# A hybrid trunk step on one core: token-major residual, with the last pass of each down-projection block by block over all five tiles

## The chip, the cores and the metric

The kernel runs on one core of one Trainium2 chip. The metric is the device time of one execution in microseconds (us); the runs of the kernel before gave a median of 3246.24 us (3 runs, 3245.65 to 3249.65).

## What is computed

Two layers of a trunk over 512 prompt tokens and 64 sample tokens (8 sequences of 8), 1024 wide, all in fp32. Each layer is a gated feed-forward block, a mixer, a second feed-forward block, and each is followed by a layer norm of the sum with the residual:

```python
for layer in range(DEPTH):
    x = layer_norm(DN_ALPHA * x + 0.5 * swiglu(x, w_ffn_in[layer, 0], w_ffn_out[layer, 0]), ln_g[layer, 0], ln_b[layer, 0])
    if layer % 2 == 0:
        y, pool_state, gm_v = pool_gmlp_mixer(...)
    else:
        y, cmp_rows, slc_rows, win_buf = nsa_mixer(...)
    x = layer_norm(DN_ALPHA * x + y, ln_g[layer, 1], ln_b[layer, 1])
    x = layer_norm(DN_ALPHA * x + 0.5 * swiglu(x, w_ffn_in[layer, 1], w_ffn_out[layer, 1]), ln_g[layer, 2], ln_b[layer, 2])
```

swiglu has a hidden width of 2752: silu(gate) times up, then the down-projection. So there are four feed-forward blocks, called f0 to f3, an even mixer between f0 and f1, an odd mixer between f2 and f3, and six layer norms.

## The kernel before

**Layout.** The residual stands feature-major: yT holds 8 tiles of 128 features by 576 tokens (512 prompt and 64 sample). A norm is therefore over partitions: TensorE (PE) sums columns with a matrix of 1/1024 (L1810), spreads mean and reciprocal over all partitions with matmuls (L1822), and keeps itself busy in between with dummy products (keep_clock, L1816); VectorE (DVE) centres and scales (L1283, L1290), ScalarE (ACT) applies gain and bias (L928, L929).

**Products.** Large products are made of three fp32r products: each operand is split into a high and a low part, and hi x hi, hi x lo and lo x hi are added up in PSUM. The splits are x_hi and x_lo for the input of a block, h_hi and h_lo for its hidden values, and w_sp for weights. `split3` (L1795 is the matmul of its helper `split`) runs each product over two halves of 288 tokens, with a 128x128 block of weights stationary. The even in-projection, both out-projections and the gate columns of the odd in-projection are plain fp32 products, which the trace shows as two records per matmul.

**Stages.** SyncE (SP) loads weights in blocks of 1 MB into a ring of four slots (L544). ACT copies a block into the high half of w_sp (`high`, L843), GpSimd (POOL) subtracts to get the low half (`low`, L651), and PE multiplies. w_sp has two buffers, so the split of block n waits until block n - 2 is done on PE. A feed-forward block runs in two halves of the hidden width. Each half has 11 gate/up blocks of 96 matmuls (the very last one has 48), then 8 down blocks of 66 matmuls, each of which makes 128 output features for all tokens. Behind a gate/up block ACT takes silu (L882) and DVE makes the product and its two parts (L1246 to L1251). Behind a down block DVE adds into yT (L1209). On ACT, the silu of block j stands ahead of the high part of block j + 2.

**The mixers.** In the even mixer PE makes z in eight chunks (L1789 to L1795), then the V part for five token tiles (L1992), while DVE normalises each V tile (L1351 to L1359) and does one group of the pooling (L1335 to L1342) per tile. In the odd mixer PE makes q, then k and v (L2044), then the gate columns (L2064). After that POOL loads cmp_w2 (L727, L728) into a part of w_room, the room that w_sp uses too; PE waits for these loads (semaphore n_in) before the products of L2089, and ACT and POOL split w1 (L1005, L732).

## Time and profile before

| what | value |
|---|---|
| median of 3 runs | 3246.24 us (3245.65 to 3249.65) |
| span of the profiled execution | 3236.3 us |
| around the span, to the median | 9.9 us |
| PE busy | 3071.3 us (95%), 23756 matmul records |
| DVE, ACT, POOL busy | 1244.0, 971.0, 929.8 us |
| mean granted clock of TensorE | 0.973 |

The span runs from the first to the last instruction of one profiled execution; its own time, with what lies around the span, is not listed apart from the three runs. A granted clock of 1.00 is 2.4 GHz, 0.50 is 1.2 GHz. Matmuls are pipelined, so the mean duration of one record is longer than the distance between two; prices of matmuls are taken from stretches divided by their counts.

### The profile page before, as it was taken

The page shows a single profiled execution, that of the slowest core. Times are in us where ns is not written, and L with a number is a line of the kernel's source. Part 1 is how long each engine was busy: PE and PEld are TensorE (multiplying, and loading weights), DVE is VectorE, ACT ScalarE, POOL GpSimd, SP SyncE. Part 2 cuts the span into 40 slices and gives each one's busy share as a digit, 9 for nine tenths or more (in the row PEclk, how much of TensorE's full clock was granted, in tenths as well). Part 3 has the DMA queues.
Part 4 walks back from the last instruction along what each step waited for, and adds up shares of the span by engine and source line. Part 5 has one row for each costly group of instructions (what it writes and reads, how often), then busy time and mean ns, then how long its engine had stood idle before and what let it go on. Part 6 is the DMA issues. An engine that isn't in the chain of part 4 may idle for free.

```text
span 3236.3 us, 55753 instructions
## 1 busy us (share of the span) xinstructions
PE 3071.3 (95%) x23756; PEld 2809.4 (87%) x23756; DVE 1244.0 (38%) x2515; ACT 971.0 (30%) x1564; POOL 929.8 (29%) x487
## 2 busy tenths in 40 slices
PE   6999999899999999999999799999999988999997
PEld 6999997689999999999899547888878866899997
DVE  3111242431112512114202567777777752311125
ACT  1211120031112311112311554555555551321212
POOL 2333320024343243343432442111111110233331
PEclk9999999999999999999997799999999999999998
DMA  7223221122322232324224102555555572223320
GB/s 151 66 84 92 58 90 54 54 78 66 96 80 67 74 87 63 104 58 95 66 72 155 56 1 96 192 216 192 195 209 208 208 201 72 74 68 89 84 68 29
DMA packets 365906, 329.32 MB, mean 102 GB/s; under 512 B 60469, under 2 KB 345397, under 8 KB 347920
## 3 DMA queue, kind: packets, MB, share of 16 engines
q1 hardware_dynamic: 322264, 180.59, 20.2%
q0 software_dynamic: 21216, 139.89, 12.2%
q10 hardware_dynamic: 22240, 6.17, 0.9%
q8 instruction: 140, 2.29, 0.3%
q14 instruction: 46, 0.38, 0.0%
HBM read 320.39 MB, written 14.58 MB: 104 GB/s over the span
## 4 chain that ended last, share of the span: by engine, by line
PE 84%; DVE 7%; issue 3%; DMA 3%; ACT 2%; POOL 1%; DVEq 0%; POOLq 0%; ACTq 0%
PE psum L1795 57%; PE psum L2077 3%; PE psum L2044 3%; PE psum L2079 3%; PE psum L2078 3%; PE psum L2265 2%; DMA big<-in_cache_l_slc_kv,idx 2%; PE psum L2245 2%; PE psum L2157 1%; PE psum L2179 1%; DVE w_room L1565 1%; PE psum L2128 1%; PE psum L2307 1%; DVE ch_lo L1406 1%; PE psum L1789 1%
## 5 line engine op out<-in xcount | busy, mean ns | idle before, releaser
L651 POOL TENSOR_TENSOR w_sp<-ring,w_sp 128x2048 fp32r<-128x2048 f32 (+2 forms) x162 | 678.4, 4188 | 1335.5 <-ACT w_sp L843 1055.6
L1795 PE MATMUL psum<-x_hi,w_sp 128*128 128x288 f32 x5888 | 1027.1, 297 | 30.8 <-POOL w_sp L651 15.9
L1795 PEld LDWEIGHTS psum<-x_hi,w_sp 128*128 128x128 f32 x5888 | 868.5, 190 | 38.4 <-ACT x_hi L928 11.0
L1795 PE MATMUL psum<-x_lo,w_sp 128*128 128x288 f32 x2944 | 621.5, 296 | 0.0
L1795 PE MATMUL psum<-h_hi,w_sp 128*128 128x288 f32 (+1 forms) x2816 | 502.0, 298 | 0.0
L1795 PEld LDWEIGHTS psum<-x_lo,w_sp 128*128 128x128 f32 x2944 | 472.1, 189 | 0.0
L1795 PEld LDWEIGHTS psum<-h_hi,w_sp 128*128 128x128 f32 (+1 forms) x2816 | 416.5, 188 | 10.5 <-issue 10.1
L843 ACT ACTIVATE w_sp<-ring 128x2048 fp32r<-128x2048 f32 (+1 forms) x162 | 275.5, 1701 | 445.4 <-PE psum L1795 406.7
L1246 DVE TENSOR_TENSOR h_hi<-act_tmp,psum 128x576 f32 (+1 forms) x88 | 66.4, 754 | 870.4 <-ACT act_tmp L882 870.4
L2077 PE MATMUL psum<-ch_hi,w_hi 128*128 128x256 f32 (+1 forms) x1056 | 322.8, 306 | 6.1 <-DVE ch_lo L1406 6.1
L882 ACT ACTIVATE act_tmp<-psum 128x576 f32<-128x576 f32 x88 | 57.3, 651 | 861.3 <-PE psum L1795 861.3
L2078 PE MATMUL psum<-ch_lo,w_hi 128*128 128x256 f32 (+1 forms) x1056 | 304.4, 288 | 0.0
L2079 PE MATMUL psum<-ch_hi,w_lo 128*128 128x256 f32 (+1 forms) x1056 | 304.3, 288 | 0.0
L1795 PE MATMUL psum<-h_lo,w_sp 128*128 128x288 f32 (+1 forms) x1408 | 301.1, 296 | 0.0
L1209 DVE SCALAR_TENSOR_TENSOR yT<-yT,psum 128x576 f32<-128x576 f32 (+1 forms) x80 | 60.3, 754 | 492.0 <-PE psum L1795 492.0
L2077 PEld LDWEIGHTS psum<-ch_hi,w_hi 128*128 128x128 f32 x1056 | 207.6, 197 | 24.1 <-issue 9.3
L1795 PEld LDWEIGHTS psum<-h_lo,w_sp 128*128 128x128 f32 (+1 forms) x1408 | 226.4, 188 | 0.0
L972 ACT ACTIVATE ch_hi<-w_room 128x512 fp32r<-128x512 f32 (+1 forms) x264 | 163.6, 621 | 159.2 <-DVE w_room L1565 136.8
L2078 PEld LDWEIGHTS psum<-ch_lo,w_hi 128*128 128x128 f32 x1056 | 207.8, 197 | 0.2
L2079 PEld LDWEIGHTS psum<-ch_hi,w_lo 128*128 128x128 f32 x1056 | 208.0, 197 | 0.0
L1565 DVE STREAM_TRANSPOSE w_room<-ring 128x512 f32<-128x512 f32 x256 | 180.4, 705 | 10.8 <-PE psum L2079 4.3
L1406 DVE TENSOR_TENSOR ch_lo<-w_room,ch_hi 128x512 fp32r<-128x512 f32 (+1 forms) x264 | 175.6, 666 | 3.3 <-ACT ch_hi L972 3.3
(276 smaller groups left out, 3402.1 us busy)
## 6 DMA issues: line engine op xcount, KB each, us to landing
ring<-in_w_ffn_in SPq DMA_DIRECT2D x168, 512.0 KB
ring<-in_w_ffn_out SPq DMA_DIRECT2D x32, 640.0 KB
ring<-in_w_ffn_out SPq DMA_DIRECT2D x32, 384.0 KB
ring<-in_w_ffn_out SPq DMA_DIRECT2D x32, 320.0 KB
extras<-in_cache_l_win_kv SPq DMA_DIRECT2D x8, 1024.0 KB, 6.4
out<-in_cache_l_win_kv SPq DMA_DIRECT2D x1, 8064.0 KB
ring<-in_w_in_even SPq DMA_DIRECT2D x6, 1024.0 KB
ring<-in_w_in_odd SPq DMA_DIRECT2D x6, 1024.0 KB
```

The source lines that it names most:

```text
L651: pool.tensor_tensor(w_sp[:, u % 2, 1, 0:w], ring[:, slot, 0:w], w_sp[:, u % 2, 0, 0:w].bitcast(F32), ALU.subtract).then_inc(lo_ready, 1)
L843: act.activation(w_sp[:, U % 2, 0, 0:w], ring[:, slot, 0:w], ACT.Copy).then_inc(hi_ready, 1)
L972: act.activation(ch_hi[:, u, :, 0:n], ch_raw[:, u, :, 0:n], ACT.Copy).then_inc(ch_high, 1)
L1246: dve.tensor_tensor(hh, gate, up, ALU.mult)
L1406: dve.tensor_tensor(ch_lo[:, u, :, 0:n], ch_raw[:, u, :, 0:n], ch_hi[:, u, :, 0:n].bitcast(F32), ALU.subtract)\
L1565: dve.transpose(ch_raw[:, pl].rearrange("p k (t c) -> p t k c", t=2), chunk_pairs[G % 2][:, :, c0:c0 + 256].rearrange("p t (k c) -> p t k ...
L1795: last = pe.matmul(out[:, c], lhsT, rhs[:, c * TH:(c + 1) * TH], start=start, stop=stop)
L2044: last = pe.matmul(psum[:, o0 * 512 + i * 256:o0 * 512 + (i + 1) * 256], xs[:, k, t0:t0 + P], ws[:, k, :], start=k == 0 and j == 0, stop=k ...
L2077: pe.matmul(out, w1_hi[:, v, r, 2 * pl + dh, :], hi, start=pl + dh + r == 0, stop=False)
L2078: pe.matmul(out, w1_hi[:, v, r, 2 * pl + dh, :], lo, start=False, stop=False)
L2079: last = pe.matmul(out, w1_lo[:, v, r, 2 * pl + dh, :], hi, start=False, stop=pl + dh + r == 5)
L2245: last = pe.transpose(bank(gp)[:, p * P:(p + 1) * P], key_slots[c % NKEY][:, p * ROW + gp * P:p * ROW + (gp + 1) * P], ident)
```

## The change

**Token-major residual.** yT is replaced by yr: four prompt tiles of 128 tokens and a sample tile of 64, each with its 1024 features in a row. The norm is done per tile on DVE (`main`): add the last half, bn_stats per half, aggregate, centre and multiply by the gain, multiply by the reciprocal root and add the bias; ACT takes the root. Gain and bias are now rows that SP spreads over all partitions (`gain_bias`), in place of the loads of lng and lnb. The PE sums, spreads and dummy products go. PE turns each normalised tile into PSUM (`turn_tile`, 8 transposes), ACT copies it to x_hi (`x_high`) and DVE subtracts to get x_lo (`x_low`). The tiles come in the order 0, 1, 2, 4, 3.

**Down-projection.** `tile_rows` has the hidden values stationary and 512 columns of weights moving: for a half p of the output features, DN = 3 blocks of up to 4 rows of 128 (2048, 2048 and 1536 columns), each over all five tiles. The sample tile takes its high and low parts as one stationary of 128. In the second half of the last pass the last block stands apart, tile by tile, with the transposes of tiles 0, 1 and 2 between.

**Lead.** The first two gate/up blocks of each feed-forward block, and the first two blocks of both in-projections, are run together (`lead`): the first 288 tokens for both, then the others, with the transposes of tiles 4 and 3 between.

**Mixers.** The even in-projection and the gate columns become three fp32r products with weights split by ACT and POOL; the gates come out feature-major and are turned back by PE (semaphores g_rows, gt_ready), and ODD_SPLIT, which counts the split blocks that POOL and ACT wait for, goes from 10 to 11. The out-projections go tile by tile like the down-projections, in plain fp32. The 16 loads of ptc move from ACT's queue to SP's, between the loads of f1 and f2.

The core of the diff:

```diff
-ODD_SPLIT = 10
...
+ODD_SPLIT = 11
...
+            def gain_bias(ln):
+                for src, dst in ((ln_g, gain), (ln_b, bias)):
+                    sp.dma_start(dst, src[ln // 3, ln % 3:ln % 3 + 1].broadcast_to([P, DM])).then_inc(gb_in, 16)
...
+            for q in range(4):
+                for i in range(4):
+                    sp.dma_start(ptc[q * 32 + i * 8:q * 32 + (i + 1) * 8, :],
+                                 page_table.rearrange("(o b) (t i) -> i o (b t)", o=1, i=4)[i].broadcast_to([8, 8 * DB]))\
+                        .then_inc(ptc_in, 16)
...
+            def x_high(x, i):
+                b = x * (TT + 1) + ORDER.index(i)
+                act.wait_ge(xt_psum, b + 1)
+                xs = x_hi[:, :, tok(i)].rearrange("p (a k) t -> p a k t", a=2)
+                for a in range(2) if i == 3 else [slice(0, 2)]:
+                    ins = act.activation(xs[:, a], turned(i)[:, a], ACT.Copy)
+                ins.then_inc(xh_ready, 1)
...
-            for q in range(4):
-                for i in range(4):
-                    act.dma_start(ptc[q * 32 + i * 8:q * 32 + (i + 1) * 8, :],
-                                  page_table.rearrange("(o b) (t i) -> i o (b t)", o=1, i=4)[i].broadcast_to([8, 8 * DB]))\
-                        .then_inc(ptc_in, 16)
+            x_high(0, 4)
+            x_high(0, 3)
...
+            def norm(ln, x, eps, after=None, early=False):
+                def root(i):
+                    act.wait_ge(var_ready, ln * (TT + 1) + ORDER.index(i) + 1)
+                    n = rows(i)
+                    act.activation(nrm[0:n, i, 2:3], nrm[0:n, i, 1:2], ACT.Sqrt, bias=eps[0:n]).then_inc(std_ready, 1)
+                if early:
+                    high_lead(after, 0)
+                    high_lead(after, 1)
+                root(0)
+                root(1)
                 if after is not None:
-                    high_next(0)
-                act.wait_ge(var_ready, ln + 1)
-                act.activation(tok[:, 2, :], tok[:, 2, :], ACT.Sqrt).then_inc(std_ready, 1)
+                    x_high(x, 0)
+                root(2)
                 if after is not None:
-                    high_next(1)
-                if ln == 1:
-                    act.wait_ge(out_done, 3 * 16)
-                for m in range(DK):
-                    act.wait_ge(norm_ready, b + m + 1)
-                    g, c = lng[:, ln, m:m + 1], lnb[:, ln, m:m + 1]
-                    if after is not None:
-                        act.activation(x_hi[:, m, :], yT[:, m, :], ACT.Identity, bias=c, scale=g).then_inc(x_high, 1)
-                    act.activation(yT[:, m, :], yT[:, m, :], ACT.Identity, bias=c, scale=g)\
-                        .then_inc(x_ready if after is None else x_full, 1)
+                    x_high(x, 1)
+                if after is not None and not early:
+                    high_lead(after, 0)
+                root(4)
+                if after is not None:
+                    x_high(x, 2)
+                    if not early:
+                        high_lead(after, 1)
...
+            high_odd(10)
             act.wait_ge(q_ready, 13)
-            act.activation(gates[:, 0:TT, :], bank(0, TT * 48).rearrange("p (i n) -> p i n", i=TT), ACT.Sigmoid)
-            act.activation(gates[0:TS, TT, :], bank(0)[0:TS, TT * 48:(TT + 1) * 48], ACT.Sigmoid).then_inc(q_free, 1)
+            act.activation(hv(gate_rows[0:48]), halves(0)[0:48], ACT.Sigmoid).then_inc(g_rows, 1)
+            act.wait_ge(gt_ready, 1)
+            act.activation(gates[:, 0:TT, :], bank(2, TT * 48).rearrange("p (i n) -> p i n", i=TT), ACT.Copy)
+            act.activation(gates[0:TS, TT, :], bank(2)[0:TS, TT * 48:(TT + 1) * 48], ACT.Copy).then_inc(q_free, 1)
...
+                def main(i):
+                    n = rows(i)
+                    tile_stats(name, c, 1, i, scale, ORDER)
+                    dve.bn_aggr(nrm[0:n, i, 0:2], nstat[0:n, i, :, :]).then_inc(var_ready, 1)
+                    dve.wait_ge(var_ready, ln * (TT + 1) + ORDER.index(i) + 1)
+                    step(dve.scalar_tensor_tensor(res(i), res(i), nrm[0:n, i, 0:1], gain[0:n], ALU.subtract, ALU.mult))
+                    dve.wait_ge(std_ready, ln * (TT + 1) + ORDER.index(i) + 1)
+                    step(dve.reciprocal(nrm[0:n, i, 3:4], nrm[0:n, i, 2:3]))
+                    dve.scalar_tensor_tensor(res(i), res(i), nrm[0:n, i, 3:4], bias[0:n], ALU.mult, ALU.add)\
+                        .then_inc(z_norm, 1)
+                dve.wait_ge(gb_in, 2 * 16 * (ln + 1))
+                for at, i in enumerate(ORDER):
+                    main(i)
+                    if x is not None and at > 0:
+                        x_low(x, ORDER[at - 1])
+                if x is not None:
+                    x_low(x, ORDER[TT])
...
-                def keep_clock(n):
-                    for i in range(n):
-                        pe.matmul(bank(3, P), ident, ident, start=True, stop=True)
...
+            def turn_tile(x, i):
+                b = x * (TT + 1)
+                if x == 0:
+                    pe.wait_ge(x_in[i], 16)
+                else:
+                    pe.wait_ge(z_norm, (x - 1) * (TT + 1) + ORDER.index(i) + 1)
+                if i == 2:
+                    pe.wait_ge(xl_ready, b + 1)
+                elif i == TT:
+                    pe.wait_ge(xl_ready, b + 2)
+                elif i == 3:
+                    pe.wait_ge(xl_ready, b + 3)
+                for k in range(DK):
+                    last = pe.transpose(turned(i)[:, k // 4, k % 4, :], res(i)[:, k * P:(k + 1) * P], ident[0:rows(i), 0:rows(i)])
+                last.then_inc(xt_psum, 1)
...
+            def lead(F, x, each=None, freed=0):
+                b = x * (TT + 1)
+                for c in range(2):
+                    cols = slice(c * TH, (c + 1) * TH)
+                    if c == 1:
+                        pe.wait_ge(xh_ready, b + 5)
+                        pe.wait_ge(xl_ready, b + 4)
+                    else:
+                        pe.wait_ge(xh_ready, b + 3)
+                        pe.wait_ge(xl_ready, b + 2)
+                    for u in range(2):
+                        hi, lo = by_two(F + u)
+                        pe.wait_ge(hi_ready, F + u + 1)
+                        if c == 0 and u == 1:
+                            pe.wait_ge(tile_free, freed)
+                            pe.wait_ge(xl_ready, b + 3)
+                        if c == 1 and u == 1:
+                            pe.wait_ge(xl_ready, b + 5)
+                        for o in range(2):
+                            for k in range(DK):
+                                pe.matmul(halves(2 * u + o)[:, c], hi[:, k, o, :], x_hi[:, k, cols], start=k == 0, stop=False)
+                        pe.wait_ge(lo_ready, F + u + 1)
+                        for o in range(2):
+                            for k in range(DK):
+                                pe.matmul(halves(2 * u + o)[:, c], lo[:, k, o, :], x_hi[:, k, cols], start=False, stop=False)
+                        if c == 0:
+                            turn_tile(x, TT if u == 0 else 3)
...
+                    def tile_rows(p, u, i):
...
+                            a, first, end = h_hi[0:n, k, tok(i)], k == 0, k == FH - 1
+                            if i < TT:
+                                pe.matmul(out, a, hi[0:n, kk, :], start=first, stop=False)
+                                pe.matmul(out, a, lo[0:n, kk, :], start=False, stop=False)
+                                last = pe.matmul(out, h_lo[0:n, k, tok(i)], hi[0:n, kk, :], start=False, stop=end)
+                            else:
+                                if not first:
+                                    pe.matmul(out[0:TS], a, lo[0:n, kk, :], start=False, stop=False)
+                                last = pe.matmul(out, h_sp[0:n, k, :], hi[0:n, kk, :], start=first, stop=end)
+                                if first:
+                                    pe.matmul(out[0:TS], a, lo[0:n, kk, :], start=False, stop=False)
+                        return last
...
+                F, x = F0 + FB, x + 1
+                for i in ORDER:
+                    last = tile_rows(1, 1, i)
+                last.then_inc(blk_done, 1)
+                pe.wait_ge(lo_ready, F)
+                for i in (0, 1, 2):
+                    tile_rows(1, 2, i).then_inc(tile_sum, 1)
+                tile_rows(1, 2, TT).then_inc(tile_sum, 1)
+                if after:
+                    turn_tile(x, 0)
+                tile_rows(1, 2, 3).then_inc(blk_done, 1)
+                if after:
+                    turn_tile(x, 1)
+                if after:
+                    turn_tile(x, 2)
...
+            def out_projection(name, n0, src, x):
+                D = DOWN_OF[name]
+                def projected(p, u, i):
+                    n = n0 + 2 * p + u
+                    v = ring[:, n % RING, :].rearrange("p (k n) -> p k n", k=4)
+                    for kk in range(4):
+                        k = u * 4 + kk
+                        last = pe.matmul(tile_bank(i, p)[0:rows(i)], src[:, k, tok(i)], v[:, kk, :], start=k == 0, stop=k == DK - 1)
+                    return last
...
-            n = n0 + 10
-            v = ring[:, n % RING, 0:DK * 48].rearrange("p (k n) -> p k n", k=DK)
-            pe.wait_ge(ring_full[n % RING], full_at(n))
+            F = F0 + 10
+            hi, lo = [w_sp[:, F % 2, d, 0:DK * 48].rearrange("p (k n) -> p k n", k=DK) for d in range(2)]
+            pe.wait_ge(lo_ready, F + 1)
             pe.wait_ge(kv_sb, 5)
-            for i, (t0, m) in enumerate(TILES):
-                for k in range(DK):
-                    last = pe.matmul(bank(0)[0:m, i * 48:(i + 1) * 48], yT[:, k, t0:t0 + m], v[:, k, :],
-                                     start=k == 0, stop=k == DK - 1)
...
+            pe.wait_ge(g_rows, 1)
+            for i, (t0, n) in enumerate(TILES):
+                last = pe.transpose(bank(2)[0:n, i * 48:(i + 1) * 48], gate_rows[0:48, t0:t0 + n], ident[0:48, 0:48])
+            last.then_inc(gt_ready, 1)
```

On PE, between the last products of f1 and the first of f2. Before, with cst, stat and tok the norm's operands:

```order
L1810 MATMUL psum<-cst,stat 128x1 [waits sums_ready,consts_in]
L1810 MATMUL psum<-cst,stat 128x1 x4
L1810 MATMUL psum<-cst,stat 128x1 [waits sums_ready]
L1810 MATMUL psum<-cst,stat 128x1 x4
L1822 MATMUL psum<-cst,tok 128x128 [waits tok_mean]
L1822 MATMUL psum<-cst,tok 128x128 x3
L1822 MATMUL psum<-cst,tok 128x64
L1816 MATMUL psum<-cst 128x128 x10
L1822 MATMUL psum<-cst,tok 128x128 [waits tok_rstd]
L1822 MATMUL psum<-cst,tok 128x128 x3
L1822 MATMUL psum<-cst,tok 128x64
L1816 MATMUL psum<-cst 128x128 x14
```

These twelve rows are all that stands between the two blocks. With the change, from the last three products of the last tile on (h_both holds the hidden values, yr the residual):

```order
L1894 MATMUL psum<-w_sp,h_both 128x512
L1895 MATMUL psum<-w_sp,h_both 128x512
L1896 MATMUL psum<-w_sp,h_both 128x512
L1808 MATMUL psum<-cst,yr 128x128 [waits z_norm]
L1808 MATMUL psum<-cst,yr 128x128 x7
L1808 MATMUL psum<-cst,yr 128x128 [waits xl_ready,z_norm]
L1808 MATMUL psum<-cst,yr 128x128 x7
L1832 MATMUL psum<-x_hi,w_sp 128x288 [waits hi_ready,xl_ready,xh_ready]
L1832 MATMUL psum<-x_hi,w_sp 128x288 x15
L1836 MATMUL psum<-x_hi,w_sp 128x288 [waits lo_ready]
L1836 MATMUL psum<-x_hi,w_sp 128x288 x15
L1808 MATMUL psum<-cst,yr 128x64 [waits xl_ready,z_norm]
```

The norm's matmuls are gone, and in their place stand the transposes, each behind the normalised tile (z_norm), and the lead, behind x_hi and x_lo (xh_ready, xl_ready).

On ACT at the same place, behind the split of f1's last block (L848 is now `high`, L874 `x_high`, L908 the root, with nrm its operand):

```order
L848 ACTIVATE w_sp<-ring 128x1536 [waits blk_done,ring_full1]
L908 ACT_TABLE_LOAD
L908 ACTIVATE nrm<-nrm,cst 128x1 [waits var_ready] x2
L874 ACTIVATE x_hi<-psum 128x8x128 [waits xt_psum]
L908 ACTIVATE nrm<-nrm,cst 128x1 [waits var_ready]
L874 ACTIVATE x_hi<-psum 128x8x128 [waits xt_psum]
L848 ACTIVATE w_sp<-ring 128x2048 [waits blk_done,ring_full2]
L908 ACTIVATE nrm<-nrm,cst 64x1 [waits var_ready]
L874 ACTIVATE x_hi<-psum 128x8x128 [waits xt_psum]
L848 ACTIVATE w_sp<-ring 128x2048 [waits blk_done,ring_full3]
L908 ACTIVATE nrm<-nrm,cst 128x1 [waits var_ready]
L874 ACTIVATE x_hi<-psum 128x8x64 [waits xt_psum]
```

The high parts of f2's first two blocks stand behind the second and the third tile's x_hi, and the root of the 64-row sample tile stands ahead of the third tile's.

On ACT at the gates of the odd mixer, before and with the change (L1005 and L1012 split w1, L964 and L968 copy k):

```order
L964 ACTIVATE big<-psum 128x576 [waits q_ready] x2
L966 ACT_TABLE_LOAD
L966 ACTIVATE big<-psum 128x192 [waits q_ready]
L967 ACTIVATE big<-psum 64x48
L1005 ACTIVATE w_hi<-ring 128x2048 [waits w1_in0,blk_done]
L1005 ACTIVATE w_hi<-ring 128x2048 [waits w1_in1]
L972 ACTIVATE ch_hi<-w_room 128x8x32 [waits ch_turned] x8
```

```order
L968 ACTIVATE big<-psum 128x576 [waits q_ready] x2
L848 ACTIVATE w_sp<-ring 128x384 [waits blk_done,ring_full2]
L971 ACT_TABLE_LOAD
L971 ACTIVATE stat<-psum 48x576 [waits q_ready]
L973 ACTIVATE big<-psum 128x192 [waits gt_ready]
L974 ACTIVATE big<-psum 64x48
L1012 ACTIVATE w_hi<-ring 128x2048 [waits w1_in0,blk_done]
L1012 ACTIVATE w_hi<-ring 128x2048 [waits w1_in1]
L979 ACTIVATE ch_hi<-w_room 128x8x32 [waits ch_turned] x8
```

A split of the gate weights, the wait for the turned gate rows (gt_ready) and two copies now stand ahead of the splits of w1.

## Rows read from the trace of the kernel before

**Rows 1.** The page, the chain that ended last, share of the span by line.

```profile
PE psum L1795 57%; PE psum L2077 3%; PE psum L2044 3%; PE psum L2079 3%; PE psum L2078 3%; PE psum L2265 2%; DMA big<-in_cache_l_slc_kv,idx 2%; PE psum L2245 2%; PE psum L2157 1%; PE psum L2179 1%; DVE w_room L1565 1%; PE psum L2128 1%; PE psum L2307 1%; DVE ch_lo L1406 1%; PE psum L1789 1%
```

**Rows 2.** The same chain in order of time: start us, us, what.

```profile
66.36 396.24 PE psum L1795 x2928
...
603.03 15.77 PE psum L1795 x64
...
699.64 406.40 PE psum L1795 x3024
...
1136.96 406.37 PE psum L1795 x3024
...
1605.23 13.04 PE psum L1795 x96
...
1633.89 14.63 PE psum L2044 x120
...
2696.22 17.96 PE psum L1795 x64
...
2794.94 406.36 PE psum L1795 x3024
```

**Rows 3.** Timeline of the start: start us, us, engine, line, operation, count [idle before].

```profile
5.47 16.83 ACTq L836 DMA_DIRECT2D lnb<-in_ln_b  x1
...
33.40 24.10 ACTq L870 DMA_DIRECT2D ptc<-in_page_table  x15
...
57.67 0.43 PE L1795 MATMUL psum<-x_hi,w_sp 128*128 128x288 f32 x2
58.83 0.65 ACT L882 ACTIVATE act_tmp<-psum 128x576 f32<-128x576 f32 x1
...
61.35 9.98 POOL L651 TENSOR_TENSOR w_sp<-ring,w_sp 128x2048 fp32r<-128x2048 f32 x2 [24.14 <-ACT w_sp L843]
```

**Rows 4.** Windows, L1795 alone: us, PE busy (count), PEld, granted clock, DMA, GB/s.

```profile
66.40:72.30 5.90, 5.90 (x25) 5.90 (x26) 0.50 0.66 178
72.60:78.50 5.90, 5.90 (x47) 5.90 (x46) 1.00 0.65 174
```

**Rows 5.** Timeline of the even mixer, the V part.

```profile
548.07 34.84 PE L1992 MATMUL psum<-ring,yT 128*128 128x256 f32 x160
...
555.18 0.70 DVE L1351 BATCH_NORM_STATS2 x_room<-psum 128x6 f32<-128x512 f32 x1 [5.63 <-PE psum L1992]
555.92 0.18 DVE L1352 BATCH_NORM_AGGREGATE x_room<-x_room 128x2 f32<-128x6 f32 x1
...
559.98 0.69 DVE L1338 SCALAR_TENSOR_TENSOR x_room<-x_room,big 128x512 f32<-128x512 f32 x1
...
589.45 0.68 DVE L1359 TENSOR_TENSOR big<-big,x_room 64x512 f32<-64x512 f32 x1
```

**Rows 6.** Timeline of the start of f2, its first block done.

```profile
1136.13 0.65 ACT L882 ACTIVATE act_tmp<-psum 128x576 f32<-128x576 f32 x1 [3.62 <-PE psum L1795]
1136.68 1.91 ACT L843 ACTIVATE w_sp<-ring 128x2048 fp32r<-128x2048 f32 x1
...
1138.66 5.02 POOL L651 TENSOR_TENSOR w_sp<-ring,w_sp 128x2048 fp32r<-128x2048 f32 x1 [1.84 <-ACT w_sp L843]
```

**Rows 7.** Timelines of PE, POOL and DVE at the gates of the odd mixer.

```profile
1736.21 10.95 PE L2064 MATMUL psum<-ring,yT 128*128 128x48 f32 x80 [0.31 <-PE psum L2044]
1750.82 13.81 PE L2089 MATMUL psum<-act_tmp,ring 128*128 128x1 f32 x64 [3.65 <-DMA act_tmp<-in_cmp_w]
...
1739.28 1.12 POOL L727 DMA_DIRECT2D w_room<-in_cmp_w  x2
...
1751.30 4.81 POOL L732 TENSOR_TENSOR w_lo<-ring,w_hi 128x2048 fp32r<-128x2048 f32 x1 [10.13 <-ACT w_hi L1005]
...
1751.65 5.74 DVE L1406 TENSOR_TENSOR ch_lo<-w_room,ch_hi 128x256 fp32r<-128x256 f32 x4
```

**Rows 8.** Timeline of the end, the last copy.

```profile
3231.52 1.22 DVE L1781 COPY big<-psum 64x1024 f32<-64x1024 f32 x1 [1.07 <-DMA out<-big]
```

More of the change, by code:

```diff
@@ L74, in constants @@
     parts["ident"] = np.eye(P)
-    parts["mean"] = np.full((P, P), 1.0 / DM)
+    parts["eps"] = np.tile(np.array([[EPS, 4 * EPS]]), (P, 1))
     parts["tri"] = (p <= np.arange(P)[None, :]) * 1.0
@@ L934, in _ @@
-            norm(0, before=0)
-            act.wait_ge(loc_in, 7 * 16)
+            norm(0, 1, four, after="even")
+            high_even(2)
+            high_even(3)
             for h in range(NG):
```

857 lines of the change are left out of this document (386 added, 471 removed).

## The prediction

> **What bounds the kernel now.** I read the chain that ended last first, by line: L1795 alone, the split matmul helper on TensorE (PE), holds 57% of the span, and the next ones are matmuls too [rows 1]. Then the same chain in order of time, which cuts the span into stretches [rows 2]. Each of the four feed-forward blocks (f0 to f3) shows as one unbroken run of 406.4 us, or 396.2 us for f0, whose first matmuls are not in it. 406.4/3024 is 134.4 ns for a 288-column fp32r matmul. f1 ends at 1106.04 and f2 at 1543.33, so one period is 437.3 us; its 3120 matmuls (2064 gate/up, 1056 down) are 419.3 us, and the gap between two blocks costs only 18.0 us. So TensorE's instructions set the end, and a gap is worth what its neighbours leave open. The timelines of the start, a gap, the two mixers and the end give the rest [rows 3, 5 to 8], the windows at the low clock the price of idling [rows 4]. The profiled span is 3236.3 us; the median of the runs is 3246.24, so 9.9 us lie around the span, which I leave as they are. The sum is made on the span and the median moved by it.
>
> **The price that decides: a 512-column fp32r matmul.** Each of the 1056 down matmuls of a block becomes part of 616 matmuls with 512 moving columns. The columns rise from 1056 x 288 = 304k to 315k, so all depends on the surplus over one column per cycle. No row has this shape. The 288-column form has 14.4 ns of surplus (134.4 against 288/2.4 = 120.0), the 256-column form 15.2 (14.63 us/120 = 121.9 against 106.7) [rows 2]. Two rows whose columns take as long as 512 at full clock (213.3 ns) show nearly none: the plain fp32 records of 256 columns, two cycles a column, at 34.84/160 = 217.8 ns [rows 5], and the 288-column fp32r form at the low clock, 25 in 5.9 us, 236 to 240 ns, which is 288/1.2 [rows 4]. Bounds: 216 below, and above 134.4 x 512/288 = 239 if the price goes by columns. I take 217, as the last two rows are nearest in length. The Trainium skill, TensorE: Matmul & The Clock Gate, section "Back-to-back issue gap", gives N/2.4 + 2.5, an estimate of 215.8 ns for 512 columns; for 288 it would give 122.5 where the row has 134.4, so the row decides there. By that rule the sum would be 3 us lower.
>
> **The change part by part.**
> *Start, -12.* Before, ACT is held by issuing the scattered loads of lnb until 22.3 and of ptc from 33.4 to 57.5, so that the first silu runs at 58.83, the third block is split on POOL at 61.35 and its matmuls start at 66.36 [rows 2, 3]. Now lnb and lng are gone and ptc's 24 us go out on SP, between f1 and f2; SP runs four ring slots ahead there, some three blocks of 96 x 134.4 ns = 12.9 us, which covers them. The opening lead (192 matmuls, 25.8 us) can start at 24 at the latest (22.3 plus one split of 1.9), at 17 if x is turned as it lands; I take 18.5, with 3 for a low clock at first, 2 for transposes and waits, and the wait behind the lead (below, 5.4): the third block's matmuls at 55 instead of 66.4.
> *Down-projections, -28.* 1056 x 134.4 = 141.9 becomes 616 x 217 = 133.7: 8.2 a block, 32.9 in four. In the second half the last gate/up block has 48 matmuls, 6.45 us, but silu, split and the low part of the next block, now 2048 wide, take 7.5 [rows 6]: 1.2 a block, 4.8 back. Adds into yr are hidden behind the matmuls of the next tile.
> *Gaps, +10.* Take T0 as the first tile's sum of the last pass; 33 wide matmuls, 7.1 us, follow on PE. DVE then needs per tile an add (0.69), bn_stats (0.70), two small steps (0.18 each), two 1024-wide passes (1.22 each) and 0.2 of hand-overs: 4.4 us [rows 5, 8]; x_low is 1.22 more. Third tile normalised: 3 x 4.4 + 1.2 = T0 + 14.4. The lead needs that tile's x_hi, and in ACT's order the root of the sample tile stands ahead of it, which waits for a second x_low, two adds and the statistics on DVE: T0 + 18.3; one copy (1.0, between 0.65 for 576 columns and 1.91 for 2048 [rows 6]) and the lead starts at T0 + 19.4. PE has idled 10 us but for three transposes, so I charge 25 matmuls at the low clock (25 x 0.106 = 2.6), 1.7 for two more transposes: the lead ends at T0 + 49.5, 16.6 beyond the 7.1 and its own 25.8. Then comes a wait which the kernel did not have: both halves of w_sp come free only as the lead ends, 2.15 us apart, and the next block needs silu, split and low part. That chain took 7.55 us (1136.13 to 1143.68) under a running block [rows 6]; now 5.4 are open, plus 1.5 for a clock that may fall. 23.5 against 18.0: +5.5 for f1 to f2. From f2 into the odd mixer: 42.4 + 6.6 (split and low part) + 2.0 clock + 25.8 = 76.8 to the end of the q blocks, against 1618.27 - 1543.33 = 74.9: +1.9. Even mixer: its in-projection falls from plain fp32 to three fp32r products, but V now arrives in one pass and DVE's tail of 34.9 us (555.18 to 590.13) no longer overlaps it [rows 5]: 42.4 + 8.6 + 25.8 + 3 (small transposes) + 15.6 (first V tile) + 34.9 = 130.3 from f0's end, against 590.13 - 462.60 = 127.5: +2.8. What PE saves there becomes DVE's wait.
> *Out-projections, -9.* 80 plain fp32 matmuls of 512 columns, by columns of the 256 row 0.871 each: 69.7 us instead of about 64 (four times the 15.77 row). But DVE normalises each tile under 7 us of the next one, so the lead (27.5 with its transposes) follows after 2.7 of transposes: 69.7 + 2.7 + 27.5 + 5.4 + 0.7 = 106, and the rest of f1 takes 1872 x 134.4 ns + 133.7 + 1.2 = 386.5. That is 492.5 against 1106.04 - 603.03 = 503.0; less the 8.2 - 1.2 already counted, -3.5. The odd one has 3201.30 - 2696.22 = 505.1: -5.6.
> *Gate rows, +14.* Before, the gate matmuls (10.95 us) run while PE would wait anyway for POOL's loads of cmp_w2, which start at 1739.28 and let PE go at 1750.82 [rows 7]. Now the gates use w_sp, whose room those loads overwrite, so POOL waits for them: 48 x 134.4 = 6.45, 1742.7, plus 1.1 and 10.4 of loading: 1754.2. After the 13.8 us of L2089 come five transposes (1.0), two ACT copies (0.5), and only then ACT's splits of w1 (3.8), which before lay in that wait; then POOL's low part (4.8), and DVE's ch_lo, which in the row took 5.74 for four because it stood still until POOL was done. The phases start at 1778.6 instead of 1764.6. Bounds: +3.4 if all but the loads hides, +17 with a slower clock.
> *End, -14.* Before 35.0 us after f3. Now four tiles of 4.4 and one of 5.1 are 22.7 after T0, 15.6 after PE's end, and 5.4 for the last copies out (3.6 behind the last copy now [rows 8], 2 more for five together): 21.
>
> Sum: -12 - 28.1 + 10.2 - 9.1 + 14 - 14 = -39: 3246.2 - 39 = **3207 us**.
>
> **Rivals.** (1) The wide matmul keeps the constant surplus of 14.4: 228 ns. For it: both fp32r rows at full clock. 2464 x 11 ns = 27, V 1.3: 3235. (2) It goes by columns, 239 ns: 2464 x 22 + 2.6 = 57 more: 3264, slower. For it: 134.4/288 and 121.9/256 differ by 2% only; against it the row at the low clock. It decides from 232 ns on, where the 39 us are gone. (3) The clock. From 58.1 to 66.36 PE idled 8.3 us [rows 2, 3], and to 72.3 its matmuls ran at 0.50 [rows 4]; the keep_clock matmuls that bridged the gaps are gone. If the low level held through all six leads, 3 x 17.6 + 3 x 20.3 = 114 more: 3321. Against it: 25 dense matmuls brought the clock back. The same page of the Trainium skill ("Part 4" and "Why this matters for your kernels") says that transposes do not count as work for the clock and that idle gaps between bursts throttle it; the trace agrees on the gap (0.50 after 8.3 us), no row parts the transposes. By it each gap costs the 2.6 charged. (4) The gate rows hide: +3.4 instead of +14: 3196. That the change does not do what it says is excluded by the order of instructions above.
>
> **How the numbers follow.** Forecast 0.57, rivals (1) 0.21, (2) 0.08, (3) 0.05, (4) 0.09. The forecast's own terms (start 49 to 61, gaps 3 us each, end 4) give 3190 to 3225. Range 3186 to 3240: it takes in the forecast, (1) and (4) and leaves out (2) and (3). 0.2%, about 6.5 us, is what a measurement here can tell from no change. Faster: 0.57 + 0.21 + 0.09, less 0.02 for sums of bad ends: 0.85; same 0.03; slower 0.08 + 0.05, of which 0.01 falls in the middle: 0.12.
>
> **What would show it.** Right: matmuls of 512 columns about 217 ns apart; PE idle about 10 us ahead of each lead at 0.50, and 5 us behind it, ended by POOL; the cmp_w2 loads after the gates and ACT's w1 splits after L2089; DVE last in the even mixer; 21 us after f3. Wrong: a spacing of 228 or more, low clock beyond the lead's first quarter, or ACT splitting w1 before L2089.

## The result and the profile after

The changed kernel takes **3230.31 us** (median of 4 runs, 3226.44 to 3233.0) against 3247.86 for the kernel before beside it (4 runs): a ratio of 0.9947, 95% interval 0.9933 to 0.9960, so 13 to 22 us faster. The forecast was 39 us faster, at 3207; the direction and the range hold, the size does not. The range holds only because it was drawn to take in rival 1 at 3235; the forecast's own terms ended at 3225.

The profiled execution spans 3230.0 us, 1.85 us less than its time. The one of before that the prediction used spans 3236.3, at the low end of that kernel's own scatter (15 runs beside later experiments gave 3236.11 to 3254.34), so the two profiles differ by 6.3 us only. A second profile of the kernel before (first experiment) is therefore set beside it: 3241.4 at a time of 3243.21. Only 1.8 us lie around a span, so most of the 9.9 us that the table of before puts there is scatter between executions. Each stretch runs from the first matmul of a feed-forward block's third weight block to the same place in the next; in the first profile of before these places are 66.36 and 12.9 us (96 matmuls) behind the starts of f1, f2 and f3 [rows 2].

| stretch, us | before | before, again | change | against the first | forecast |
|---|---|---|---|---|---|
| start to f0 | 66.4 | 66.4 | 51.7 | -14.7 | -12 |
| f0 to f1 | 646.2 | 646.8 | 646.4 | +0.2 | -7.7 |
| f1 to f2 | 437.3 | 440.3 | 442.8 | +5.5 | -1.5 |
| f2 to f3 | 1658.0 | 1659.5 | 1672.1 | +14.1 | +3.3 |
| f3 to the end | 428.4 | 428.4 | 417.1 | -11.4 | -21 |
| span | 3236.3 | 3241.4 | 3230.0 | -6.3 | -38.9 |

The start won what was forecast; each stretch with a down-projection in it came out 7 to 11 us worse. The places themselves, with the wait ahead of each (timeline of TensorE after: start us, us, operation [idle before, and what ended it]); they answer to [rows 2, 3]:

```profile
51.67 0.61 PE L1776 MATMUL psum<-x_hi,w_sp 128*128 128x288 f32 x1 [5.29 <-POOL w_sp L676]
...
698.02 0.61 PE L1776 MATMUL psum<-x_hi,w_sp 128*128 128x288 f32 x1 [6.70 <-POOL w_sp L676]
...
1140.79 0.61 PE L1776 MATMUL psum<-x_hi,w_sp 128*128 128x288 f32 x1 [5.30 <-POOL w_sp L676]
...
2812.93 0.61 PE L1776 MATMUL psum<-x_hi,w_sp 128*128 128x288 f32 x1 [5.29 <-POOL w_sp L676]
```

The wait behind the lead that the prediction spoke of is there, 5.3 us (6.7 behind an out-projection, at f1), ended by POOL's low part. Next the two down passes of f1, first in the kernel before (windows, line L1795 alone: us, PE busy (count), PEld, granted clock, DMA share, GB/s; the windows take in a neighbour or two besides the 528 matmuls):

```profile
827.70:898.05 70.35, 70.35 (x530) 70.35 (x529) 1.00 0.33 92
1032.60:1106.05 73.45, 73.43 (x529) 70.70 (x528) 1.00 0.34 95
```

and after, the matmuls that read h_both alone (a DVE column is added); the second window takes in eight transposes (0.84 us) between the last two tiles:

```profile
815.90:885.87 69.97, 69.95 (x308) 56.48 (x308) 1.58 (x3) 1.00 0.28 76
1021.60:1096.65 75.05, 74.21 (x308) 55.03 (x308) 1.22 (x3) 1.00 0.34 80
```

Half as many matmuls take the same time: 70.0 / 308 = 227 ns each, not 217. The gap behind f1, the lead and the wait behind it (windows, all of TensorE; columns PE, PEld, DVE, ACT, POOL, clock, DMA, GB/s):

```profile
1096.65:1106.40 9.75, 2.96 (x16) 2.32 (x16) 9.41 (x13) 4.22 (x6) 4.50 (x1) 0.66 0.00 0
1106.40:1135.50 29.10, 29.05 (x208) 28.59 (x208) 12.70 (x15) 7.15 (x8) 5.19 (x2) 0.94 0.27 73
1135.50:1140.75 5.25, 0.00 (x0) 0.00 (x0) 5.12 (x6) 2.68 (x3) 4.83 (x2) 0.68 0.00 0
```

DVE is busy for 9.41 of the 9.75 us in which TensorE turns two tiles (2.96) and waits. Within the lead the low clock covers the head only, 0.52 in its first 3.85 us, then 1.00; it falls again in the wait behind it (0.68). The gates (timelines of TensorE, POOL, ACT and DVE), which answer to [rows 7]; the last row, of L2118, is the first product with w1, where the odd mixer's phases start:

```profile
1730.40 0.43 PE L1776 MATMUL psum<-x_hi,w_sp 128*48 128x288 f32 x2 [0.31 <-PE psum L2087]
...
1736.46 0.42 PE L1776 MATMUL psum<-x_hi,w_sp 128*48 128x288 f32 x2
...
1737.27 1.12 POOL L735 DMA_DIRECT2D w_room<-in_cmp_w  x2 [3.79 <-PEq L2109]
...
1744.34 13.81 PE L2130 MATMUL psum<-act_tmp,ring 128*128 128x1 f32 x64 [7.46 <-DMA act_tmp<-in_cmp_w]
1758.09 0.74 PE L2135 MATMUL psum<-cst,stat 48*128 48x48 f32 x5
...
1759.18 3.70 ACT L1012 ACTIVATE w_hi<-ring 128x2048 fp32r<-128x2048 f32 x2
...
1763.32 5.73 DVE L1397 TENSOR_TENSOR ch_lo<-w_room,ch_hi 128x256 fp32r<-128x256 f32 x4
...
1768.30 0.45 PE L2118 MATMUL psum<-ch_hi,w_hi 128*128 128x128 f32 x1 [9.48 <-DVE ch_lo L1397]
```

The rest of the odd mixer, from there to its out-projection, runs from 1764.49 to 2696.22 in the kernel before [rows 2] and from 1768.30 to 2705.04 here (the first row is from the timeline of TensorE before, the second from the chain that ended last, after):

```profile
1764.49 0.45 PE L2077 MATMUL psum<-ch_hi,w_hi 128*128 128x128 f32 x1
```

```profile
2705.04 58.79 PE psum L1950 x128
```

That is 931.7 and 936.7 us. This stretch scatters: the second profile of the kernel before has 935.9, and the experiments below, none of which edits it, have 933.0 to 946.6.

The even mixer's mixing matmuls, which wait for DVE's last V tile as forecast [rows 5]:

```profile
577.91 0.58 PE L2041 MATMUL psum<-extras,big 128*128 128x128 f32 x1 [23.40 <-DVE big L1350]
```

and the last tile's last pass at the end, where [rows 8] had a copy; TensorE ended at 3209.79, 20.2 us ahead of the span's end:

```profile
3222.48 1.28 DVE L1249 SCALAR_TENSOR_TENSOR yr<-yr,nrm,extras 128x1024 f32<-128x1024 f32 x1
```

### The profile page after: what moved, and what is told of

Read it like the earlier page. It is cut to its first block and busy times, and to the rows that moved or that the text cites. A ratio compares the mean times of both kernels' runs of the same rounds, so it can differ in the third digit from the quotient of the medians.

```text
span 3230.0 us, 49575 instructions
## 1 busy us (share of the span) xinstructions
PE 3011.7 (93%) x21525; PEld 2600.1 (80%) x21525; DVE 1201.4 (37%) x2596; ACT 912.7 (28%) x1480; POOL 948.3 (29%) x478
## 5 line engine op out<-in xcount | busy, mean ns | idle before, releaser
L676 POOL TENSOR_TENSOR w_sp<-ring,w_sp 128x2048 fp32r<-128x2048 f32 (+2 forms) x153 | 696.6, 4554 | 1404.6 <-ACT w_sp L848 1404.6
L1776 PE MATMUL psum<-x_hi,w_sp 128*128 128x288 f32 x5408 | 951.0, 298 | 38.5 <-POOL w_sp L676 36.1
L1776 PEld LDWEIGHTS psum<-x_hi,w_sp 128*128 128x128 f32 x5408 | 803.4, 190 | 41.6 <-POOL w_sp L676 37.5
L1776 PE MATMUL psum<-x_lo,w_sp 128*128 128x288 f32 (+1 forms) x2704 | 582.7, 297 | 0.0
L1776 PEld LDWEIGHTS psum<-x_lo,w_sp 128*128 128x128 f32 (+1 forms) x2704 | 439.1, 190 | 0.2
L848 ACT ACTIVATE w_sp<-ring 128x2048 fp32r<-128x2048 f32 (+2 forms) x153 | 280.7, 1835 | 554.4 <-PE psum L1900 409.5
L1272 DVE TENSOR_TENSOR h_both<-act_tmp,psum 128x576 fp32r<-128x576 f32 x88 | 66.3, 753 | 869.6 <-ACT act_tmp L892 869.4
L2118 PE MATMUL psum<-ch_hi,w_hi 128*128 128x256 f32 (+1 forms) x1056 | 322.0, 305 | 15.5 <-DVE ch_lo L1397 15.5
L1894 PE MATMUL psum<-w_sp,h_both 128*128 128x512 f32 (+1 forms) x704 | 281.1, 399 | 4.4 <-POOL w_sp L676 4.4
L1895 PE MATMUL psum<-w_sp,h_both 128*128 128x512 f32 (+1 forms) x704 | 274.6, 390 | 0.0
L1896 PE MATMUL psum<-w_sp,h_both 128*128 128x512 f32 (+1 forms) x704 | 274.0, 389 | 0.0
L2118 PEld LDWEIGHTS psum<-ch_hi,w_hi 128*128 128x128 f32 x1056 | 206.5, 196 | 33.7 <-issue 18.9
L1894 PEld LDWEIGHTS psum<-w_sp,h_both 128*128 128x128 f32 (+1 forms) x704 | 132.0, 187 | 51.5 <-issue 20.6
L1896 PEld LDWEIGHTS psum<-w_sp,h_both 128*128 128x128 f32 (+1 forms) x704 | 132.1, 188 | 28.2
```

The costliest lines, as they stand in the source:

```text
L676: pool.tensor_tensor(w_sp[:, F % 2, 1, 0:w], ring[:, n % RING, 0:w], w_sp[:, F % 2, 0, 0:w].bitcast(F32), ALU.subtract).then_inc(lo_ready, 1)
L848: act.activation(w_sp[:, F % 2, 0, 0:w], ring[:, n % RING, 0:w], ACT.Copy).then_inc(hi_ready, 1)
L1776: last = pe.matmul(out[:, c], lhsT, rhs[:, c * TH:(c + 1) * TH], start=start, stop=stop)
L1894: pe.matmul(out, a, hi[0:n, kk, :], start=first, stop=False)
L1895: pe.matmul(out, a, lo[0:n, kk, :], start=False, stop=False)
L1896: last = pe.matmul(out, h_lo[0:n, k, tok(i)], hi[0:n, kk, :], start=False, stop=end)
```

## The experiments

Ratios are to the kernel before, run beside each; the changed kernel's is 0.9947. Stretches are those of the table.

**The kernel before, once more.** No edit.

> The kernel before, profiled once more beside the others. The shown profile of it spans 3236.3 us, its timed runs 3245.7 to 3249.7; the changed kernel's span lies 1.85 us below its time. Theory A: executions of the kernel before differ, and this one spans 3243 to 3248, with 7 to 11 us more in a stage that a table by stage will name; then the change is to be compared with this profile. Theory B: the span is 3236 again, the time 3246, and 10 us lie around the span of this kernel alone; then the 6.3 us between the two spans are what the stages gained, and 11 us more lie outside them.

The span is 3241.4, its time 3243.21: theory A in kind, but with 5.1 us in place of 7 to 11. Of them 3.0 lie between f1 and f2, and all of these in the norm there. The same stretch of the same program, from f1's last product to f2's first, in the first profile and in the second:

```profile
1106.05:1119.25 13.20, 11.44 (x88) 11.47 (x89) 8.10 (x16) 7.87 (x8) 4.53 (x1) 0.87 0.22 62
```

```profile
1106.65:1122.85 16.20, 14.46 (x87) 14.49 (x88) 8.06 (x16) 7.84 (x8) 4.54 (x1) 0.68 0.24 65
```

The work is the same, the granted clock 0.87 and 0.68. So some microseconds of the kernel before hang on the clock in its norms, and a forecast made on one execution carries that.

**The wide matmul's price.** First with fewer columns:

```diff
-        out = tile_bank(i, p)
+        out = tile_bank(i, p)[:, 0:320]
-            pe.matmul(out, a, hi[0:n, kk, :], ...)
+            pe.matmul(out, a, hi[0:n, kk, 0:320], ...)
```

> The down matmuls of the four feed-forward blocks move 320 columns in place of 512, and the sums take 320 (192 of 512 output features of each half get no down-projection). In the first pass the 512-column matmul stands 227 ns from the next one, 13.4 more than 512/2.4 = 213.3; the 288-column form 133.3, 13.3 more than 120.0. Theory A (a constant of 13.4 ns a matmul, whatever its length): 133.3 + 13.4 = 147 ns, 45.2 us for the 308 matmuls of a first pass. Theory B (by columns, 227/512): 142 ns, 43.7 us. Theory C (the step of my forecast: the surplus vanishes with length, about 14 at 288 and 4 at 512): was to show 217 at 512, and would give about 146 here; it stands only if the 227 come from something else that goes away with shorter blocks, such as the sums on DVE.

The first pass of f0 (windows, h_both alone):

```profile
169.75:215.96 46.21, 45.58 (x308) 44.84 (x308) 1.58 (x3) 1.00 0.39 109
```

46.21 us, 1 us over theory A's 45.2. The distance between two neighbours has a median of 147 ns, theory A's value; what exceeds it is one wait for POOL's low part, behind which two distances are 895 and 250 ns. At 512 columns the median is 227 ns, 13.7 over 213.3 (the expectation's 13.4 is a slip). So 13.3 ns at 288 columns and 13.7 at 320 and 512: **the surplus is a constant of each matmul**, and my theory C of a surplus that vanishes with length has fallen. Then the same products as two matmuls of 256 columns each, in outline:

```diff
-    pe.matmul(out, a, w, start=start, stop=stop)
+    pe.matmul(out[:, 0:256], a, w[:, 0:256], start=start, stop=False)
+    pe.matmul(out[:, 256:512], a, w[:, 256:512], start=False, stop=stop)
```

> Each down matmul of 512 columns in the feed-forward blocks is issued as two of 256 with the same stationary; the same products, twice the instructions. Theory A (13.4 ns a matmul whatever its length): a pair takes 240 ns in place of 227, 308 pairs 74 us in place of 70; 33 us more in the span of 3230. Theory B (the price goes by columns): 227 ns a pair, no difference. Theory C (the step of the forecast, no surplus on long ones): the wide form would have to be 217; its 227 in the changed kernel already speak against it.

```profile
169.00:242.85 73.85, 73.80 (x616) 73.68 (x616) 1.58 (x3) 1.00 0.27 76
```

73.8 us a first pass as theory A has it, 3.8 more than the wide form; the span is 3254.5, 24.5 longer in place of 33. The 256-column form stands 119.6 ns apart, a surplus of 12.9, so the constant holds within a nanosecond. The sum was put too high: the second passes are only 3.2 us longer, and part of these lies beside the norm.

**Padding the last 64 rows.** In the second half of each block, in outline:

```diff
-    n = P if h == 0 or k < FH - 1 else FL
+    n = P
+    step(dve.memset(h_both[FL:P, FH - 1, :].bitcast(F32), 0.0))
```

> The last 64 rows of hidden values are padded to 128 with zeros in the second half of each block, so that every down matmul has a stationary of 128 rows; one DVE memset a block is added. Theory A (changing between 128 and 64 rows of the stationary costs about 0.1 to 0.2 us each time): the second pass of the down-projection falls from 240.3 to about 227.5 ns a matmul, 3.9 us in each of four blocks, 16 us in all. Theory B (the slower pass comes from DVE's sums on the same banks or from the order of the tiles): the pass stays at 240 ns, and the time within 2 us.

The second pass of f0 after the edit, and in the changed kernel (windows, h_both alone):

```profile
371.60:442.95 71.35, 70.65 (x308) 56.48 (x308) 1.23 (x3) 1.00 0.25 83
```

```profile
374.30:449.35 75.05, 74.23 (x308) 55.02 (x308) 1.21 (x3) 1.00 0.24 79
```

Theory A holds for the pass, 3.6 to 3.8 us in each block, and fails for the sum: 0.994 (0.9919 to 0.9961), no difference from the changed kernel that can be measured, and a span 3.0 shorter. Behind f1 the lead started 11.0 us after the last down matmul in place of 9.8: matmuls that lie beside DVE's norm win nothing when they go faster. That accounts for 1.2 to 1.5 of the 3.7 in each of three gaps. Of the rest, 5.4 us in all lie in the odd mixer from its phases on (942.2 us in place of 936.7), where the edit touches nothing and the time scatters; another 3.5 lie in the even mixer, and their cause is not settled.

**The lead by blocks.** In the second half of the lead, in outline:

```diff
-    for u in range(2): hi(u); lo(u)
-    for u in range(2): x_lo(u); blk_done
+    for u in range(2): hi(u); lo(u); x_lo(u); blk_done
```

> In the second half of the lead the whole of the first block (high, low, x_lo) comes before the second, so that the first buffer of w_sp and the first block's sums are done 48 matmuls, 6.4 us, earlier. Theory A (the wait behind the lead is silu, split and low part, begun too late): the wait of 5.3 us ahead of each third block falls to 1 to 1.5 us, 4.2 us in each of four feed-forward blocks and some 4.5 in each of two in-projections, 26 us in all, up to 8 more where the low clock behind the lead goes: about 3200 us. Theory B (the third block waits for its weights from memory, or POOL is the bound): the wait stays at 5 us or comes back ahead of the fourth block, and the time stays within 5 us of the changed kernel's 3230.

**0.9828** (0.9803 to 0.9853), 3189.22 us, theory A and more. The wait behind the lead of f2 (waits of TensorE: us in total, times, longest):

```profile
PE psum L1776 <- POOL w_sp L676: 1.1, 1, 1.1
```

against 5.3 in the changed kernel. The stretches fall by 4.5, 14.1, 4.4, 16.1 and 1.7 us, 40.8 in all. In f2 it is 4.2 of wait, and the 864 matmuls behind it stand at 133.4 ns in place of 135.2, 1.5 us, as the granted clock there is 1.00 in place of 0.99. The two in-projections won more than put down: their wait of 6.7 went to under 1, and their leads with the wait take 6.9 and 5.9 us less.

**The gate rows turned early.** The five transposes are moved ahead of the 64 small products, in outline:

```diff
+    pe.wait_ge(g_rows, 1)
+    (five transposes, gt_ready)
     pe.wait_ge(n_in, 4 * 16)
     (64 products, hb_ready)
-    pe.wait_ge(g_rows, 1)
-    (five transposes, gt_ready)
```

> The five transposes of the gate rows stand ahead of the 64 small products of L2130 in place of behind them. Theory A (ACT's two copies and its splits of w1, then POOL's and DVE's low parts, are exposed only because they wait for these transposes): ACT's splits of w1 start at about 1740 in place of 1759.18, and the first phase follows the 64 products within 1 us in place of 9.5: 8 to 9 us faster than the changed kernel. Theory B (the loads of cmp_w2 or POOL's queue hold w1's low part anyway): the phases start within 3 us of where they did, and no more than 3 us are won. A remainder at the low clock up to the phases would cost the same in both.

Timelines of ACT and TensorE:

```profile
1738.06 3.70 ACT L1012 ACTIVATE w_hi<-ring 128x2048 fp32r<-128x2048 f32 x2
...
1743.92 13.81 PE L2134 MATMUL psum<-act_tmp,ring 128*128 128x1 f32 x64 [6.22 <-DMA act_tmp<-in_cmp_w]
...
1757.60 0.45 PE L2118 MATMUL psum<-ch_hi,w_hi 128*128 128x128 f32 x1
```

Theory A: the splits start at 1738.06, and the phases stand right behind the products, 10.3 us earlier against the third block of f2. At f3 6.4 of it are left, as the odd mixer took 941.1 us from its phases on in place of 936.7; the ratio is 0.9914 (0.9894 to 0.9935).

**ptc back on ACT,** its 16 loads issued behind the opening lead's last x_hi.

> The 16 loads of ptc go back to ACT's queue, behind the x_hi of the opening lead, and leave SP's. Theory A (issuing them holds ACT for 24 us, and so the first silu and the third block's split): ACT is held from about 29 to 53, the third block's matmuls start at 61 to 63 in place of 51.7, and nothing is won between f1 and f2, where SP has blocks ahead: 9 to 11 us slower than the changed kernel. Theory B (the start is won by the loads of the norm's gain and bias alone, or by the lead): the third block starts within 3 us of 51.7.

Timeline of ACT:

```profile
30.17 19.78 ACTq L880 DMA_DIRECT2D ptc<-in_page_table  x15
49.98 1.28 ACT L892 ACT_TABLE_LOAD   x1 [19.30 <-issue]
51.27 0.65 ACT L892 ACTIVATE act_tmp<-psum 128x576 f32<-128x576 f32 x1
```

ACT is held to 49.98, the first silu stands at 51.27 in place of 44.27, and the third block starts at 58.67: 7.0 of the start's 14.7 us. That is theory A, about 3 us smaller than I put it, as the issues took 20 us and not 24. From f1 to f2 it stays at 442.9.

**No lead.** All five tiles are turned first, then the two blocks follow whole, in outline:

```diff
+    turn_tile(x, TT); turn_tile(x, 3)
+    pe.wait_ge(xh_ready, b + 5); pe.wait_ge(xl_ready, b + 5)
+    for u in range(2): (split3 over all 576 tokens)
```

> The changed kernel without the lead: all five tiles are turned first, then the first two blocks run one after the other over all 576 tokens. Theory A (the lead hides the norms of the last two tiles, and its wait of 5.3 us gives part of that back): behind f0, f1 and f2 the first block starts some 13 us later and the wait behind it goes, 4 us more in each; behind the two out-projections 3 us more; with some 3 us at the start 3250 in time. Theory B (the lead wins nothing, because DVE's chain ends at the same time): 3230 or less.

Waits of TensorE behind f1:

```profile
PE psum L1808 <- DVE yr L1249: 15.3, 3, 5.9
```

3243.66 us, 0.9995 (0.9981 to 1.0010): without the lead no gain is left that can be measured. TensorE waits 15.3 us behind f1 for DVE's tiles (4.0, with 2.8 for ACT's x_hi, in the changed kernel), and f2's first block starts 14.1 us later after f1's last down matmul than the lead did. Theory A, 6 us smaller than put down.

**ACT's order in the gap,** in outline:

```diff
-    root(4)
     x_high(x, 2)
+    root(4)
     high_lead(after, 1)
```

> On ACT the third tile's x_hi comes ahead of the root of the 64-row sample tile. Theory A (the lead waits for that x_hi, and ACT for the sample tile's statistics on DVE): the lead starts 1.6 to 1.8 us earlier in the three gaps where ACT has this order on the path (behind f0, f1 and f2): 5 us in all. Theory B (DVE or the third tile's x_low, or the weights' low part, holds the lead as well): less than 1 us in each gap, no difference to be measured.

Waits of TensorE between f1 and f2's third block:

```profile
PE psum L1808 <- DVE yr L1249: 5.5, 2, 4.0
PE psum L1832 <- ACT x_hi L874: 1.1, 1, 1.1
PE psum L1832 <- DVE yr L1227: 1.1, 1, 1.1
```

The lead starts 1.7 us earlier and then waits inside for DVE, 1.4 ahead of the sample tile's transposes and 1.1 ahead of the second block; f1 to f2 takes 444.6, 1.8 longer, where theory A had it 1.6 to 1.8 shorter and theory B unchanged. The ratio is 0.9977 (0.9963 to 0.9991), so the order of the changed kernel is the better one.

**All four,** and **the three without ACT's order.**

> The lead by blocks, the gate rows turned ahead of the small products, the padded rows and ACT's new order together. The lead by blocks alone took the span from 3230.0 to 3189.2, the gate rows to 3223.0, the padded rows to 3227.0; ACT's order is taken at 5. Theory A (they lie in different places and add up): 3230 - 41 - 7 - 3 - 5 = 3174 in the span, about 3176 in time. Theory B (DVE's chain of five tiles sets the gaps, so that padding and ACT's order win the same microseconds, and the attention gives back what the gate rows win): 3182 to 3188.

> The lead by blocks, the gate rows turned early and the padded rows, with ACT's order as in the changed kernel. Theory A (an earlier root order only makes the lead start early and then wait inside for DVE; in the run with that order alone the third block stood 1.5 us later behind f1): 1 to 1.5 us less than with all four in each of three gaps, 3171 in time. Theory B (ACT's order makes no difference): 3175, as with all four.

All four: 3175.54 us, 0.9783 (0.9761 to 0.9805), the time of theory A. That is in part luck, as one of its terms, 5 us won by ACT's order, came out as a loss when tried alone; the profiled span is 3179.6 in place of 3174. The three: 3173.35, 0.9778 (0.9753 to 0.9803). The times don't part the two; by stretches the three are 2.6, 2.1 and 2.5 us shorter where that order acts.

**Dummy matmuls in the gap,** added to the three:

```diff
     turn_tile(x, 1)
+    for _ in range(16): pe.matmul(bank(0, P), ident, ident, start=True, stop=True)
     turn_tile(x, 2)
+    for _ in range(10): pe.matmul(bank(0, P), ident, ident, start=True, stop=True)
```

> The same three with 16 and 10 dummy matmuls of 128 columns on TensorE, behind the transposes of the second and of the third tile, into a bank that is free there. Theory A (the low clock at which the lead begins costs time): the lead's first 16 matmuls stand 133 ns apart in place of 250, the third tile's transposes take 1.1 us in place of 1.97, and 2 to 3 us go in each of three gaps, 8 in all: 3163. Theory B (DVE's chain of five tiles sets the gap, and a faster lead only waits inside, ahead of the sample tile's transposes and of the second block): the granted clock stays at 1.00 through the gap, but the third block starts within 1 us of where it did: 3171.

The gap behind f1 and the lead, in the three and with the dummies (windows, all engines):

```profile
1072.20:1083.05 10.85, 3.06 (x16) 2.43 (x16) 10.51 (x14) 4.22 (x6) 4.50 (x1) 0.67 0.00 0
1083.05:1111.90 28.85, 28.77 (x208) 28.31 (x208) 13.55 (x17) 7.50 (x8) 9.09 (x3) 0.95 0.27 74
```

```profile
1070.05:1080.95 10.90, 7.99 (x68) 7.61 (x68) 10.56 (x14) 4.25 (x6) 4.52 (x1) 1.00 0.01 2
1080.95:1108.80 27.85, 27.64 (x208) 26.94 (x208) 13.53 (x17) 7.39 (x9) 9.08 (x2) 1.00 0.28 76
```

Both theories in part: the clock stays at 1.00 and the lead takes 1.0 us less, but it starts no earlier (10.9 us), as DVE and ACT set that. **3161.83 us, 0.9747** (0.9723 to 0.9770), the fastest here, 2.5% under the kernel before. That this is theory A's time is luck too: of the 7.4 us between the two profiled spans only 3.4 lie in the three gaps with their leads, and 3.6 in the odd mixer from its phases on (934.9 in place of 938.5), where there are no dummies. Of the 11.5 us between the two medians the dummies are therefore shown to win 3.4.

## Why the prediction was right and wrong

*The start* (-12, measured -14.7) held with its parts: a lead at 16.4, a wait of 5.3 behind it, and ACT free of ptc (7.0 by experiment).

*The down-projections* (-28) are **the step that failed**, by the price of 217 ns. I chose it between 216 and 239 because two rows as long as 512 columns showed little surplus, a plain fp32 record and an fp32r form at the low clock. Neither is this form at this clock. The two fp32r rows at full clock said a constant of 14 to 15 ns [rows 2], and at 320 and 512 columns it is 13.7. Ten ns on 616 matmuls are 6.2 us a block. The mean of 134.4 hid a second thing: at full clock the 288-column form stands at 133.3, and every pass with 64-row stationaries in it is longer (73.4 against 70.3 before, 74.2 against 70.0 after), and the wide form loses 4.2 us a block by it, which my flat price left out. Per block the down matmuls take 144.2 us after; before it is 143.4, the two windows less three neighbours. Nothing is won by 512 columns, where I had counted 8.2: 9 us a block, 36 in four, more than the 33 by which the span missed. With the rows padded the two passes take 140.6 us. The new wait, put at 1.2 a block though 7.55 less 6.45 is 1.1, was 1.09.

*The rule of the Trainium skill* that I weighed (TensorE: Matmul & The Clock Gate, "Back-to-back issue gap", an estimate of 215.8 ns for 512 columns, and by the page the gap of a single matmul by itself) lies 11 ns under the 227 measured in this stream; the measurement decides.

*The gap* from f1 to f2 (forecast +5.5) came out some 3 us better: the stretch missed by 7.0, and the down-projection with the eight transposes in it by 9.7 (145.0 - 143.4 + 1.1 = +2.7 in place of -7.0). The longer last pass after the first tile's sum (9.8 us, not 7.1) lies beside DVE's chain, which is what sets the gap. Behind f1 the lead started 19.3 us after the first tile's sum began to be added and ended at 48.3 (forecast 19.4 and 49.5); behind f0 it was 19.7 and 49.7.

*The even mixer, the out-projections and the end* held within 2 us: DVE is last in the mixer (23.4 us of wait), out-projection and lead hide the norm, and 20.2 us follow f3's last matmul (21).

*The gate rows* (+14) held in mechanism: transposes, splits of w1 and low parts stand behind the small products, 10.2 us exposed. But the loads of cmp_w2, which I let end 3.4 us later, did not: from POOL's issue to the release it was 7.1 us here and 11.5 before [rows 7], and from the first gate product to the release 13.9 and 14.6. So from that product to the phases it is 9.6 us more, not 14. The odd mixer behind them, for which the sum has no term, took 5.0 us more, within its scatter.

*Rival 1*, the constant surplus, was the case: its 228 ns and 3235 us stand against 227 and 3230.31. It had 0.21, because I trusted the nearness in length over the likeness in form. Rival 3 fell, as the low clock never goes beyond the first quarter of a lead, and rival 4 fell in the changed kernel; turning the rows early makes it true.

## What to carry to other kernels

A price for a shape that no row has is to be taken from rows of the same form at the same clock, and as a constant a matmul plus its columns; other forms of equal length don't stand in for it. Where a buffer comes free only at the end of a merged step, order the step so that its first part is finished first: here that alone was worth some 40 us, more than twice what the change itself won. And matmuls that lie beside a longer chain on another engine cost nothing and win nothing; a faster pass ahead of DVE's norm was given back in part at once.

## What the runs showed of the hardware

The surplus of 13 to 14 ns a matmul shows at full clock only: at the low clock the 288-column form stood at 236 to 240 ns [rows 4], no more than 288/1.2. The width of the stationary hardly matters to it: the gates' 48-column stationaries stood 131.7 ns apart. What it is was not tried.

A change between 128 and 64 rows of the stationary costs about 0.2 us in these rows, 0.1 at each of two starts (TensorE after; the first two of these starts lie 0.33 us ahead of the next, the third 0.24):

```profile
1095.33 0.40 PE L1896 MATMUL psum<-w_sp,h_both 128*128 128x512 f32 x1
1095.66 0.50 PE L1894 MATMUL psum<-w_sp,h_both 64*128 64x512 f32 x1
1095.99 0.39 PE L1895 MATMUL psum<-w_sp,h_both 64*128 64x512 f32 x1
1096.23 0.39 PE L1896 MATMUL psum<-w_sp,h_both 64*128 64x512 f32 x1
```

DVE's pass with two inputs in SBUF stands still while POOL subtracts (timelines of DVE and POOL in f0's gap):

```profile
451.59 1.28 DVE L1246 SCALAR_TENSOR_TENSOR yr<-yr,nrm,extras 128x1024 f32<-128x1024 f32 x1
...
461.04 5.17 POOL L676 TENSOR_TENSOR w_sp<-ring,w_sp 128x2048 fp32r<-128x2048 f32 x1 [1.85 <-ACT w_sp L848]
...
464.50 2.79 DVE L1246 SCALAR_TENSOR_TENSOR yr<-yr,nrm,extras 128x1024 f32<-128x1024 f32 x1
```

The third row ends at 467.29, 1.08 us after POOL's, and takes 2.79 in place of 1.28. All eight of these passes in the changed kernel that began under a subtraction of POOL end 1.08 to 1.09 us after it; a pass of L1249 that had begun ahead of the subtraction took 1.28 in all three cases. The Trainium skill (SBUF — State Buffer, "SBUF: two separate sides") says that such a DVE operation and GpSimd share a port pair that one of them holds for its whole instruction; the trace agrees.
